# The order of the score matmuls of a differential attention: all high parts and then all low parts, or tile by tile

## The chip, the cores and the metric

The kernel runs on one core of a Trainium2 chip. The metric is the device time of one execution in microseconds (us); the median of three runs is taken. One more execution was recorded by the hardware profiler.

## What is computed

One inference step of a backbone of two layers. Each layer projects 1024 latent and 128 context tokens (1152 in all) of width 1024, feeds three parallel branches (a gated linear recurrence, a differential attention, a Fourier mixing), merges them and projects back. The change lies in the attention branch. For each of 4 heads there are two softmaxes (m = 0, 1), whose weighted difference multiplies the values:

```python
def block(q_blk):                       # 128 queries at a time
    s = jnp.einsum('bqhmd,bkhmd->bhmqk', q_blk, k).astype(jnp.float32)
    p = jax.nn.softmax(s, axis=-1)
    w = (p[:, :, 0] - lam * p[:, :, 1]).astype(v.dtype)
    return jnp.einsum('bhqk,bkhe->bqhe', w, v)
```

The width of a query or key is DH_B = 64. Latent queries see 1024 latent and 128 cached keys (1152); context queries see the 128 context keys.

## The kernel before

The kernel is written engine by engine, each engine with its own list of instructions, and the engines wait for one another by counters. The order on TensorE is therefore that of the code below. For each layer it is: projections of the recurrence and its chunks, then for each attention head its projections and the scores stage, and after the last head the output gates, merges, the Fourier branch and the last projection. The loop over heads runs two heads in one pass.

Products are made in a split precision. An operand x is held as a high part in the fp32r type and a low part x - high(x), and a product is the sum of high x high, low x high and high x low. In `product` (L327), which makes all large projections, these are three matmuls of 128 rows (128 partitions of contraction) by 384 columns in a row, with the weights w_hi, w_lo, w_hi, into one bank of PSUM.

For the scores, the contraction is only 64 wide, so the first two terms share one matmul. `b_qs[:, m]` holds the high part of the queries of softmax m in its own 64 partitions and the low part in the other 64; `b_kh[:, m]` holds the high part of the keys in both. The 128-row matmul at L551 gives high x high plus low x high. The 64-row matmul at L553 multiplies the high queries (`b_qs[rows, m]`) by the low keys (`b_kl[rows]`) and adds to the same bank. The queries are the stationary operand, the keys the moving one.

The scores stage of a head goes over nine blocks i of 128 queries, eight latent ones and one of the context (i = CTX = 8). `scores(i, m)` fills three banks of PSUM with 128 x 384 scores each (NT = 3 tiles; a context block has one tile of 128 columns), and has one wait at its beginning (L542: the exponential of block i - 1 has read these banks) and one increment, `b_sc`, at its last matmul. After it VectorE takes the greatest of a row (`greatest`, L1246), ScalarE the exponential (L911, `exponentials`) into `b_p`, VectorE the difference of the two softmaxes (L1253 to L1258, `weights`). TensorE transposes these weights in groups of three (`transposed`, L525) into two banks that take turns, ScalarE copies them to `b_wt` (L891), and TensorE multiplies them by the values (`values`, L536), 18 matmuls for two blocks. The order of these on TensorE is written out:

```python
for i in range(CH):
    scores(i, 0)
    if i % 2 == 0 and i >= 4:
        values(i - 3)
    if i >= 2:
        transposed(i - 2, 0)
        transposed(i - 2, 1)
    scores(i, 1)
    if i >= 2:
        transposed(i - 2, 2)
```

A head has 16 calls of `scores` with three tiles and 2 with one. Ahead of the first, TensorE waits for the values of the head, which ScalarE copies (L882 counts them).

Of the kernel before, what the change touches and what calls it, by code (L numbers as in the profile page):

```python
# [26 lines left out]
P = 128  # L27
# [4 lines left out]
T = T_LAT + T_CTX  # L32
# [6 lines left out]
TILE = 384  # L39
NT = T // TILE  # L40
CH = T // P
CL = T_LAT // P
CTX = CL
# [24 lines left out]
def mixer_kernel(nc, x_in, w_full, w_half, ada_w, params, squares, masks, rope, dft_t, dft_c,  # L68
# [125 lines left out]
    with ctx:  # L194
        ps = ctx.enter_context(nc.psum_tensor("ps", [P, 8, 512], F32))
# [123 lines left out]
        def _(pe):  # L319
# [67 lines left out]
            with pe.Fori(0, DEPTH) as l:  # L387
# [87 lines left out]
                with pe.Fori(0, HEADS // 2) as hp:  # L475
                    for hh in range(2):
# [63 lines left out]
                        def scores(i, m):  # L540
                            if i:
                                pe.wait_ge(b_exp, a * 18 + (2 * i + m - 1))  # L542
                            rows = slice(m * DH_B, (m + 1) * DH_B)
                            qs = slice(i * P, (i + 1) * P)
                            if i == CTX:
                                tiles = [(slice(T, T + P), ps[:, 3 * m, 0:P])]
                            else:
                                tiles = [(slice(t * TILE, (t + 1) * TILE), ps[:, 3 * m + t, 0:TILE])
                                         for t in range(NT)]
                            for ks, o in tiles:  # L550
                                pe.matmul(o, b_qs[:, m, qs], b_kh[:, m, ks], start=True, stop=False)  # L551
                            for ks, o in tiles:
                                mm = pe.matmul(o, b_qs[rows, m, qs], b_kl[rows, ks], start=False, stop=True)  # L553
                            mm.then_inc(b_sc, 1)

# [11 lines that stand above are left out]
# [21 lines left out]
                with pe.Fori(0, HEADS // 2) as gp:  # L588
                    for s in range(2):
                        project(l * NBLK + (gp * 2 + (C0 + s)), s)  # L590
                    for s in range(2):
# [7 lines left out]
                        for d2 in range(4):  # L599
                            pe.wait_ge(c_out, g1 * 3)  # L600
                            for dd in range(2):
                                re, im, tab = parts[2 * d2 + dd]
                                o = ps[:, 3 + d2, dd * 256:(dd + 1) * 256]
# [8 lines left out]
                        for d in range(CH):  # L612
                            o = ps[:, 3 + d // 4, (d % 4) * P:(d % 4 + 1) * P]
# [857 lines left out]
```

## Time and profile before

| | |
|---|---|
| runs | 3603.62, 3609.23, 3603.75 us; median 3603.75 |
| profiled execution | 3603.62 us, of which the span from the first to the last instruction is 3600.8 us |
| TensorE matmul busy | 3324.8 us, 92% of the span |
| VectorE, ScalarE, GpSimd busy | 1289.1, 1127.0 and 657.6 us |
| mean granted TensorE clock | 0.951 of full speed |

In the rows of a profile PE is TensorE (PEld its weight loads, PEq its sequencer), DVE is VectorE, ACT is ScalarE, POOL is GpSimd and SP is SyncE. L553 is line 553 of the kernel. A shape such as 64\*128 64x384 is that of the stationary operand and of the moving one. Matmuls are pipelined: the record of one ends after the next has begun, so the time that a matmul takes from its engine is the distance of two starts, and not the duration of a record. A timeline joins neighbouring instructions of one kind into one row with their count.

### The profile page before, as it was taken

Reading aid. Unit: us, or ns where it says so; the run is one execution under the profiler, and the core shown is the slowest. Engines: PE = TensorE matmul, PEld = TensorE weight load, DVE = VectorE, ACT = ScalarE, POOL = GpSimd, SP = SyncE. Lnnn points to the kernel's source line nnn. Section 1 sums busy time; section 2 is a strip of 40 time slices with the busy share of each in tenths; the row PEclk is TensorE's granted clock in tenths of the full one; section 3 lists DMA queues with packets and bytes.
Section 4 is the critical chain, followed back from the end, with each engine's and each line's share of the span. In section 5 each row is a group of like instructions: output and inputs, shape, how many; then the busy total and the mean of one; then the engine's idle time right before and its main releaser. Section 6 shows DMA issues by size and latency. Waiting matters only on the chain.

```text
span 3600.8 us, 48234 instructions
## 1 busy us (share of the span) xinstructions
PE 3324.8 (92%) x18040; PEld 3023.3 (84%) x18040; DVE 1289.1 (36%) x1787; ACT 1127.0 (31%) x1987; POOL 657.6 (18%) x404
## 2 busy tenths in 40 slices
PE   6789888999999999999988988899999999999999
PEld 2389888777779999999978888877767899999998
DVE  0254345644562022212225345544465311221231
ACT  1333333544454110221123333354354511012111
POOL 0011211110012222223211211111001122222321
PEclk9899999889899999999999999989889999999999
DMA  7200000000000111101320100000000011110132
GB/s 313 107 31 26 32 23 30 23 33 26 21 19 27 41 38 47 53 27 42 135 96 26 33 22 21 31 33 33 20 14 33 18 41 40 42 54 28 44 113 100
DMA packets 49371, 174.25 MB, mean 48 GB/s; under 512 B 5168, under 2 KB 12336, under 8 KB 45744
## 3 DMA queue, kind: packets, MB, share of 16 engines
q1 hardware_dynamic: 28800, 92.29, 7.9%
q10 hardware_dynamic: 20400, 79.63, 5.8%
q8 instruction: 114, 1.87, 0.2%
q14 instruction: 57, 0.47, 0.0%
HBM read 146.20 MB, written 25.69 MB: 48 GB/s over the span
## 4 chain that ended last, share of the span: by engine, by line
PE 82%; DVE 6%; issue 4%; ACT 4%; DVEq 2%; ACTq 2%; DMA 0%
PE ps L327 58%; PE ps L536 4%; PE ps L553 3%; PE ps L376 2%; PE ps L551 2%; PE ps L425 2%; PE ps L525 2%; DVE stat L1246 1%; PE ps L358 1%; DVEq L1120 1%; PE ps L487 1%; PE ps L604 1%; PE ps L495 1%; ACTq L768 1%; ACT a_at L765 1%
## 5 line engine op out<-in xcount | busy, mean ns | idle before, releaser
L327 PE MATMUL ps<-h_hi,w_hi 128*128 128x384 f32 x3648 | 1242.3, 341 | 60.1 <-DVE h_lo L1073 31.2
L327 PE MATMUL ps<-h_hi,w_lo 128*128 128x384 f32 x3648 | 1225.0, 336 | 0.0
L327 PE MATMUL ps<-h_lo,w_hi 128*128 128x384 f32 x3648 | 1224.5, 336 | 0.0
L327 PEld LDWEIGHTS ps<-h_hi,w_hi 128*128 128x128 f32 x3648 | 689.5, 189 | 73.2 <-issue 50.3
L294 POOL CAST w_hi<-w_raw 128x1024 fp32r<-128x1024 f32 x200 | 188.7, 944 | 2890.5 <-PE ps L327 2875.6
L327 PEld LDWEIGHTS ps<-h_hi,w_lo 128*128 128x128 f32 x3648 | 689.4, 189 | 4.6 <-issue 1.9
L327 PEld LDWEIGHTS ps<-h_lo,w_hi 128*128 128x128 f32 x3648 | 689.0, 189 | 0.0
L296 POOL TENSOR_TENSOR w_lo<-w_raw,w_hi 128x1024 fp32r<-128x1024 f32 x200 | 468.6, 2343 | 16.0
L1246 DVE TENSOR_REDUCE stat<-ps 128x1 f32<-128x1152 f32 x144 | 176.3, 1236 | 132.5 <-PE ps L553 131.8
L1287 DVE TENSOR_TENSOR m_p<-ps,m_g 128x384 f32<-128x384 f32 x96 | 53.5, 558 | 438.9 <-PE ps L327 438.9
L942 ACT ACTIVATE m_g<-ps 128x384 f32<-128x384 f32 x144 | 70.9, 492 | 437.5 <-PE ps L327 437.2
L911 ACT ACTIVATE b_p<-ps,stat 128x1152 f32<-128x1152 f32 x144 | 162.0, 1126 | 127.5 <-DVE stat L1246 126.3
L327 PE MATMUL ps<-y_lo,w_hi 128*128 128x384 f32 x576 | 192.4, 334 | 0.0
L327 PE MATMUL ps<-y_hi,w_hi 128*128 128x384 f32 x576 | 192.4, 334 | 0.0
L327 PE MATMUL ps<-y_hi,w_lo 128*128 128x384 f32 x576 | 192.4, 334 | 0.0
L425 PE MATMUL ps<-a_q,a_km 128*128 128x128 f32 x1008 | 148.3, 305 | 29.1 <-ACT a_km L736 25.5
L425 PEld LDWEIGHTS ps<-a_q,a_km 128*128 128x128 f32 x1008 | 137.5, 208 | 42.4 <-DVE a_q L1118 26.5
L551 PE MATMUL ps<-b_kh,b_qs 128*128 128x384 f32 (+1 forms) x400 | 136.9, 458 | 32.0 <-ACTq L882 21.8
L536 PE MATMUL ps<-b_wt,b_v 128*128 128x256 f32 (+1 forms) x592 | 147.3, 404 | 12.3 <-ACT b_wt L891 12.3
L536 PEld LDWEIGHTS ps<-b_wt,b_v 128*128 128x128 f32 x592 | 116.6, 203 | 39.1 <-ACT b_wt L891 18.1
L553 PE MATMUL ps<-b_kl,b_qs 64*128 64x384 f32 (+1 forms) x400 | 138.5, 460 | 0.0
L551 PEld LDWEIGHTS ps<-b_kh,b_qs 128*128 128x128 f32 x400 | 85.5, 249 | 55.6 <-ACT b_p L911 28.6
(197 smaller groups left out, 3560.5 us busy)
## 6 DMA issues: line engine op xcount, KB each, us to landing
w_raw<-in_w_full SPq DMA_DIRECT2D x152, 512.0 KB, 3.3
ada_slabs<-in_ada_w ACTq DMA_DIRECT2D x16, 1536.0 KB, 8.3
w_raw<-in_w_half SPq DMA_DIRECT2D x48, 256.0 KB, 2.6
x_res<-x_keep ACTq DMA_DIRECT2D x2, 4608.0 KB, 15.3
x_keep<-X ACTq DMA_DIRECT2D x16, 576.0 KB, 2.8
out_x_new<-X ACTq DMA_DIRECT2D x16, 576.0 KB, 4.1
b_rope<-in_rope ACTq DMA_DIRECT2D x8, 1024.0 KB, 4.9
X<-in_x_t ACTq DMA_DIRECT2D x1, 4608.0 KB, 17.2
```

The source lines that it names most:

```text
L294: pool.tensor_copy(w_hi[:, slot, 0:kt, :], raw).then_inc(w_hi_done, 1)
L296: pool.tensor_tensor(w_lo[:, slot, 0:kt, :], raw, w_hi[:, slot, 0:kt, :].bitcast(F32), ALU.subtract).then_inc(w_split, 1)
L327: mm = pe.matmul(ps[:, t, 0:TILE], w[:, slot, k, :], r[:, k, cols], start=(k == 0 and i == 0), stop=(k == kt - 1 and i == 2))
L376: mm = pe.matmul(ps[0:2, n, :], cond[:, k, :], slabs[:, s % 6, n * 512:(n + 1) * 512], start=(k == 0), stop=(k == KD - 1))
L425: mm = pe.matmul(o, a_km[:, lev % 2, cs], both_ways(a_q2, c, 1 << lev), start=True, stop=True)
L525: mm = pe.transpose(o[:, c * P:(c + 1) * P], b_p[i % 3][:, 0, kt * P:(kt + 1) * P], ident)
L536: mm = pe.matmul(o[:, 0:wide], b_v[:, vt, :], b_wt[:, kt, 0:wide], start=(kt == 0), stop=(kt == CH - 1 or i == CTX))
L551: pe.matmul(o, b_qs[:, m, qs], b_kh[:, m, ks], start=True, stop=False)
L553: mm = pe.matmul(o, b_qs[rows, m, qs], b_kl[rows, ks], start=False, stop=True)
L911: act.activation(dst, src, ACT.Exp, bias=stat[:, i % 3, m:m + 1], accum_out=stat[:, i % 3, 2 + m:3 + m]).then_inc(b_exp, 1)
L942: act.activation(m_g[:, t, :], ps[:, t, 0:TILE], ACT.Sigmoid).then_inc(tile_free[t], 1)
L1246: dve.tensor_reduce(stat[:, i % 3, m:m + 1], src, AX.X if i == CTX else AX.XY, ALU.max, negate=True).then_inc(b_max, 1)
```

## The change

The two loops over the tiles of one call become one: for each tile the 128-row matmul and then the 64-row matmul that adds to the same bank. The list of slices and banks is worked out inside the loop.

```diff
-                            if i == CTX:
-                                tiles = [(slice(T, T + P), ps[:, 3 * m, 0:P])]
-                            else:
-                                tiles = [(slice(t * TILE, (t + 1) * TILE), ps[:, 3 * m + t, 0:TILE])
-                                         for t in range(NT)]
-                            for ks, o in tiles:
+                            for t in range(1 if i == CTX else NT):
+                                ks = slice(T, T + P) if i == CTX else slice(t * TILE, (t + 1) * TILE)
+                                o = ps[:, 3 * m + t, 0:ks.stop - ks.start]
                                 pe.matmul(o, b_qs[:, m, qs], b_kh[:, m, ks], start=True, stop=False)
-                            for ks, o in tiles:
                                 mm = pe.matmul(o, b_qs[rows, m, qs], b_kl[rows, ks], start=False, stop=True)
                             mm.then_inc(b_sc, 1)
```

## Rows read from the trace of the kernel before

**Rows 1.** The page: busy time of each engine, and the chain by engine.

```profile
PE 3324.8 (92%) x18040; PEld 3023.3 (84%) x18040; DVE 1289.1 (36%) x1787; ACT 1127.0 (31%) x1987; POOL 657.6 (18%) x404
...
PE 82%; DVE 6%; issue 4%; ACT 4%; DVEq 2%; ACTq 2%; DMA 0%
```

**Rows 2.** The page's groups: count, busy us, mean ns, idle before.

```profile
L551 PE MATMUL ps<-b_kh,b_qs 128*128 128x384 f32 (+1 forms) x400 | 136.9, 458 | 32.0 <-ACTq L882 21.8
...
L553 PE MATMUL ps<-b_kl,b_qs 64*128 64x384 f32 (+1 forms) x400 | 138.5, 460 | 0.0
```

**Rows 3.** Timeline of TensorE over the second head: start and duration in us.

```profile
783.50 0.77 PE L551 MATMUL ps<-b_kh,b_qs 128*128 128x384 f32 x3 [2.72 <-ACTq L882]
...
785.17 1.33 PE L551 MATMUL ps<-b_kh,b_qs 128*128 128x384 f32 x3
786.43 1.33 PE L553 MATMUL ps<-b_kl,b_qs 64*128 64x384 f32 x3
...
817.53 0.77 PE L551 MATMUL ps<-b_kh,b_qs 128*128 128x384 f32 x3
818.23 0.79 PE L553 MATMUL ps<-b_kl,b_qs 64*128 64x384 f32 x3
818.94 0.55 PE L525 MATMUL ps<-sq_c,b_p 128*128 128x128 f32 x3
...
843.34 0.31 PE L551 MATMUL ps<-b_kh,b_qs 128*128 128x128 f32 x1
843.58 0.33 PE L553 MATMUL ps<-b_kl,b_qs 64*128 64x128 f32 x1
843.83 0.88 PE L525 MATMUL ps<-sq_c,b_p 128*128 128x128 f32 x6
```

**Rows 4.** Windows over heads 1, 2 and 4: engines' busy us, granted clock, DMA.

```profile
668.70:728.00 59.30, 55.33 (x226) 40.21 (x226) 41.83 (x54) 32.65 (x62) 0.41 (x1) 0.80 0.03 9
783.50:846.00 62.50, 58.56 (x226) 42.46 (x226) 41.69 (x54) 32.62 (x62) 0.39 (x1) 0.75 0.03 9
...
1024.70:1082.00 57.30, 52.35 (x226) 37.69 (x226) 41.92 (x54) 32.64 (x63) 0.42 (x1) 0.86 0.03 10
```

**Rows 5.** Timeline of TensorE in a projection, at 1.2 and at 2.4 GHz.

```profile
3479.53 0.52 PE L327 MATMUL ps<-h_lo,w_hi 128*128 128x384 f32 x1
3479.85 0.52 PE L327 MATMUL ps<-h_hi,w_hi 128*128 128x384 f32 x1
...
3485.28 0.33 PE L327 MATMUL ps<-h_hi,w_lo 128*128 128x384 f32 x1
3485.45 0.33 PE L327 MATMUL ps<-h_lo,w_hi 128*128 128x384 f32 x1
```

**Rows 6.** Timeline in narrow windows: the three L551 of one call singly.

```profile
674.08 0.69 PE L551 MATMUL ps<-b_kh,b_qs 128*128 128x384 f32 x1 [0.28 <-ACT b_p L911]
...
674.57 0.52 PE L551 MATMUL ps<-b_kh,b_qs 128*128 128x384 f32 x1
...
674.88 0.52 PE L551 MATMUL ps<-b_kh,b_qs 128*128 128x384 f32 x1
675.34 0.69 PE L553 MATMUL ps<-b_kl,b_qs 64*128 64x384 f32 x1
```

**Rows 7.** TensorE's waits over the span: us in total, times, longest us.

```profile
PE ps L525 <- ACT b_wt L891: 13.0, 32, 0.6
...
PE ps L551 <- ACT b_p L911: 10.2, 34, 0.7
```

**Rows 8.** Timeline: first and last L551 of head 1 and of head 4.

```profile
668.73 1.30 PE L551 MATMUL ps<-b_kh,b_qs 128*128 128x384 f32 x3 [2.73 <-ACTq L882]
...
725.26 0.31 PE L551 MATMUL ps<-b_kh,b_qs 128*128 128x128 f32 x1
...
1024.75 1.30 PE L551 MATMUL ps<-b_kh,b_qs 128*128 128x384 f32 x3 [2.72 <-ACTq L882]
...
1078.99 0.31 PE L551 MATMUL ps<-b_kh,b_qs 128*128 128x128 f32 x1
```

## The prediction

> **What bounds the kernel now.** I read the page's busy shares and its chain first. TensorE is busy in 92% of the span and carries 82% of the chain that ended last [rows 1], so a microsecond added to TensorE's own stream reaches the end unless TensorE was waiting there anyway. The changed lines are the two matmuls of the attention scores, L551 and L553, 400 records each [rows 2]. There are as many weight loads as matmuls in the page (18040 each, [rows 1]): a weight load is issued for every matmul, whether or not the weights repeat, so the old order saved no load that the new one has to pay.
>
> Next the timeline of TensorE. In the scores stage of one head [rows 3], a call of `scores` is three matmuls of 128 rows (L551) and three of 64 rows (L553). Two things are to be seen. The clock: the first nine calls of this head take 1.26 us for each three, the later seven some 0.70 us. The windows give the granted clock as 0.75 on average over this head, 0.80 and 0.86 over heads 1 and 4 [rows 4]; it is at 0.50, which is 1.2 GHz, for the slow part and at 1.00, 2.4 GHz, for the rest. And an excess: three matmuls in a row take more than three times the pace of one. The pace of a 384-column matmul that follows another of the same row count is 0.32 us at 1.2 GHz and 0.17 us at 2.4 GHz, although each of these has other weights than the one before it and some return to a bank just written [rows 5]. Inside a three of the scores stage the pace is the same 0.32 us (674.57 to 674.88), but the first of the three, begun right after a change of row count, takes 0.49 us to the second (674.08 to 674.57), and the last takes 0.46 us until the first of the next three starts (674.88 to 675.34) [rows 6].
>
> **The price of one change of row count.** At 1.2 GHz a three lasts 1.26 us (785.17 to 786.43, and 674.08 to 675.34) where three at pace last 0.96: I take the excess as 0.295 us, since the trace's decimals put the threes between 1.25 and 1.26. At 2.4 GHz a three of 64-row matmuls lasts 0.71 us (818.23 to 818.94) where three at pace last 0.52: 0.19 us [rows 3, 5]. Each three has one entry and one exit, so this is the price of one full change (half going in, half coming out). What else changes there? Weights and moving tile change at every projection matmul too and cost nothing [rows 5]; an accumulation into a bank written before is there as well. What is left is 128 rows against 64. The rule of the Trainium skill that bears on it is in TensorEngine Tiling (Array Packing), Key Properties: changing the tiling mode, and not only the tile, drains TensorE. By that rule the new order drains at every matmul, and the rows above, 0.19 and 0.30 us at each place where 128 rows meet 64, agree with it.
>
> Does the price hold when each matmul stands alone between two changes, as it will? The context tile (i = 8) already runs so: one L551, one L553, then transposes. Its 64-row matmul of 128 columns lasts 0.25 us to the next start (843.58 to 843.83) [rows 3]. With 256 more columns at 2.4 GHz (0.107 us) that makes 0.36 us, and pace plus price is 0.173 + 0.19 = 0.36 us. The two ways agree. At 1.2 GHz no such lone matmul is in the trace; there I take 0.32 + 0.295 = 0.615 us. The bound from below is that entry and exit overlap when they meet, so that only the smaller half is paid (0.09 us at 2.4 GHz and 0.13 us at 1.2 GHz); from above, the slow price everywhere. I take the full price, since the lone matmul of the context tile is the nearest row. The Trainium skill's page TensorE: Matmul & The Clock Gate, Single matmul latency, puts a lone matmul at (219 + N)/1.2 ns cold and (398 + N)/2.4 ns warm; for N = 384 that is an estimate of 502 and 326 ns, and by it the switches would add about 85 us and not the 124 us below.
>
> **The change part by part.** It removes no instruction and adds none: 800 matmuls, the same operands, the same columns, the same waits and the same single increment after the last one. The list of tiles is replaced by arithmetic at build time, which is no work on the chip. Only the order differs: hi, hi, hi, lo, lo, lo becomes hi, lo, hi, lo, hi, lo. A call had two changes of row count (into the 64-row matmuls, and out of them to a transpose, a value matmul or the next call, all of 128 rows); now it has six. The context call has one tile and stays as it is. So 4 more changes in each of 16 calls in each of 8 heads: 512.
>
> How many at which clock: the windows give the slow time of a head as 2 x (1 - clock) x length, 31 us in head 2, 24 in head 1, 16 in head 4 [rows 4]. Counted in the timeline, that is nine calls in head 2 and in head 3, eight in head 1, six in head 4, and layer 2 repeats the four. That is 64 slow and 64 fast. 64 x 4 x 0.295 = 75.5 us, and 64 x 4 x 0.19 = 48.6 us: together 124 us of TensorE time.
>
> What hides some of it: TensorE's waits in this stage. It waits 10.2 us in 34 places for the exponential of the previous block (L551 on L911) and 13.0 us in 32 places for a bank that ScalarE reads (L525 on L891) [rows 7]. A longer call for the one softmax covers the reduction and exponential of the other, so I take all of the first away and half of the second: 17 us. All of both would be 23 us. VectorE and ScalarE can't take over as the bound: over head 2 they are busy 41.7 and 32.6 of 62.5 us [rows 4], and their work doesn't grow. Behind the last scores of a head nothing of the next head waits except TensorE itself, so nothing gives the rest back: its added time moves all later work by as much. The weight blocks of the next projection come in earlier relative to their use, and were not waited for here.
>
> **The clock.** The slow stretch of a head begins after TensorE's wait of 2.7 us ahead of the first scores [rows 3] and goes on for 16 to 31 us of calls with two changes of row count each. A projection, whose matmuls follow one another without a gap, was out of it after 6 us (the rows at 3479 are slow, those at 3485 fast, [rows 5]). In heads 2 and 3 the clock rises only under the first 18 value matmuls, which come after the ninth call and have no gap and no change of rows; in heads 1 and 4 it rose before, among the calls. With a gap at every matmul of a call I expect no such early rise: heads 1 and 4 become like head 2. First to last L551 is 59.84 us in head 2, 56.53 in head 1, 54.24 in head 4 [rows 3, 8], so 3.3 + 5.6 = 8.9 us a layer, 17.8 for two, and 8 more calls pay the slow price instead of the fast one: 8 x 4 x 0.105 = 3.4 us. Together 21 us. After the rise I expect it to hold, as the calls at 2.4 GHz are already broken up by waits of 0.3 to 0.6 us without a fall.
>
> **The sum.** The profiled execution took 3603.62 us (span 3600.8), within 0.2 us of the median of the runs, 3603.75. 3603.6 + 75.5 + 48.6 - 17 + 21 = 3732 us, 3.6% slower.
>
> **Rivals.**
> - The full price and the clock's pattern as now: the same sum without the 21 us, 3711 us. It shares the mechanism of the forecast and lies in its range. Both together: 0.66, own range 3700 to 3755.
> - Entry and exit overlap in lone matmuls, and only the smaller half is paid: 64 x 4 x 0.13 + 64 x 4 x 0.09 = 56 us, less 17 of waits, 3643 us, with the clock's 21 us 3664. For it: 64-row and 128-row weight loads might run while the drain goes on. Against: the context tile. 0.13.
> - The clock falls again, or stays low, in the second half of each head, as there is now a gap at every matmul. Seven calls a head at 3.7 instead of 2.2 us: 56 x 1.5 = 84 us, with the transposes between them, which double too (some 20 us), 3835 us; for half of it some 3785. Against: the stretch with waits today does not fall. 0.09.
> - A change costs more when they come in every matmul, by up to a third: 3732 + 41 = 3773 us. 0.05.
> - On the other side, not slower: the longer calls close the waits of 0.28 us and TensorE counts as busy through its drains, so the clock stays at 2.4 GHz from the first calls. A head's slow stretch of 24 to 31 us would then shrink by some 4 to 7 us even with the new changes in it (nine calls of 2.2 us, transposes and the first values are about 24 us), which cancels the 4 to 6 us that the fast half of the head gains: about 3602 us. It decides only if the slow clock vanishes altogether. Against: calls with a third of the changes run at the slow clock today. 0.04.
> - The change does nothing: the delay belongs to something that occurs once in a call whatever the order, such as the return to the first bank. Then 3604 us. Against: the exit to transposes (818.94, other bank, other data) costs the same as the entry. 0.03.
>
> **How the numbers follow.** Likeliest 3732 us. The range goes from 3685 us, between the half price and the unchanged clock, to 3775 us, which takes in the dearer change: about 0.72 plus the parts of the neighbouring cases that fall inside, some 0.8. Two per thousand is about what a measurement of this kernel can tell from no change. Slower by more than that: all cases but the last two, 0.93; the same 0.04; faster 0.03.
>
> **What would show it.** In the profile after: still 400 records each of L551 and L553, and alternating in the timeline one by one; starts some 0.36 us apart at 2.4 GHz and 0.61 us at 1.2 GHz; a call of 2.2 and 3.7 us; the wait of L551 for L911 gone; nine slow calls in every head; VectorE's wait for L553 longer by the same amount as the head. I am wrong in the price if neighbours start 0.26 or 0.45 us apart, wrong in the cause if they start 0.17 and 0.32 us apart, and wrong on the clock if its average over a head is far from 0.7.

## The result and the profile after

The changed kernel is slower: 3742.6 us (median of four runs, 3739.4 to 3745.5) against 3606.5 us of the kernel before in the same comparison, a ratio of 1.037 with a 95% interval of 1.035 to 1.039. The profiled span went from 3600.8 to 3736.7 us. The change renumbers the lines: L551 and L553 of before are L548 and L549 of after, and behind them L911 is L907, L1246 is L1242, L891 is L887.

The page after, its busy times and three groups, and below them the group of the page before that belongs to L1242:

```profile
PE 3474.5 (93%) x18040; PEld 3057.8 (82%) x18040; DVE 1288.7 (34%) x1787; ACT 1128.3 (30%) x1987; POOL 657.8 (18%) x404
...
L1242 DVE TENSOR_REDUCE stat<-ps 128x1 f32<-128x1152 f32 x144 | 177.5, 1237 | 272.0 <-PE ps L549 272.0
...
L548 PE MATMUL ps<-b_kh,b_qs 128*128 128x384 f32 (+1 forms) x400 | 224.9, 562 | 21.8 <-ACTq L878 21.8
L549 PE MATMUL ps<-b_kl,b_qs 64*128 64x384 f32 (+1 forms) x400 | 227.0, 568 | 0.0
```

```profile
L1246 DVE TENSOR_REDUCE stat<-ps 128x1 f32<-128x1152 f32 x144 | 176.3, 1236 | 132.5 <-PE ps L553 131.8
```

The counts are those of [rows 1, 2], to the instruction. VectorE, ScalarE and GpSimd have the same work; only TensorE is busy longer, by 150 us, and the two changed lines account for it (136.9 and 138.5 us became 224.9 and 227.0; records of neighbours overlap, so the lines grow by more than the engine). VectorE's wait for the last matmul of a call grew from 131.8 to 272.0 us, about as much as the stages grow (below).

The timeline of TensorE in the first head after, at the slow and at the fast clock, and across the end of a call; each matmul is a row now, since neighbours are of different kinds:

```profile
667.62 0.66 PE L548 MATMUL ps<-b_kh,b_qs 128*128 128x384 f32 x1 [2.73 <-ACTq L878]
...
668.82 0.69 PE L548 MATMUL ps<-b_kh,b_qs 128*128 128x384 f32 x1
669.44 0.69 PE L549 MATMUL ps<-b_kl,b_qs 64*128 64x384 f32 x1
...
711.38 0.42 PE L548 MATMUL ps<-b_kh,b_qs 128*128 128x384 f32 x1
711.74 0.44 PE L549 MATMUL ps<-b_kl,b_qs 64*128 64x384 f32 x1
712.10 0.44 PE L548 MATMUL ps<-b_kh,b_qs 128*128 128x384 f32 x1
...
713.58 0.55 PE L525 MATMUL ps<-sq_c,b_p 128*128 128x128 f32 x3
713.89 0.42 PE L548 MATMUL ps<-b_kh,b_qs 128*128 128x384 f32 x1
...
721.83 5.84 PE L536 MATMUL ps<-b_wt,b_v 128*128 128x256 f32 x18
...
737.69 4.15 PE L536 MATMUL ps<-b_wt,b_v 128*128 128x256 f32 x18 [0.26 <-ACT b_wt L887]
```

Starts are 0.62 us apart at 1.2 GHz and 0.37 us at 2.4 GHz, where matmuls with equal row counts stand 0.32 and 0.17 us apart [rows 5]. A call takes 2.2 us at the fast clock (711.38 to 713.58). By the medians of all calls that lie at one clock, a call went from 1.425 to 2.200 us at the fast clock and from 2.515 to 3.682 us at the slow one.

The trace also shows what TensorE does in the extra time. The matmuls that follow those at 669.44 and at 714.24, with their weight loads (PEld):

```profile
670.05 0.29 PEld L548 LDWEIGHTS ps<-b_kh,b_qs 128*128 128x128 f32 x1 [0.33 <-issue]
670.05 0.69 PE L548 MATMUL ps<-b_kh,b_qs 128*128 128x384 f32 x1
...
714.61 0.19 PEld L548 LDWEIGHTS ps<-b_kh,b_qs 128*128 128x128 f32 x1 [0.19 <-issue]
714.61 0.44 PE L548 MATMUL ps<-b_kh,b_qs 128*128 128x384 f32 x1
```

Each load starts together with its own matmul. That is so for 768 of the 800 score matmuls after and for only 272 of 800 before, where nearly all the others have their weights loaded during the matmul ahead of them. The load of a lone matmul lasts 0.285 us at the slow clock and 0.186 us at the fast one, nearly the extra distance of two starts (0.30 and 0.20 us). So the number of loads is the same, but the new order no longer hides them. That the load is the whole price is argued from these nearly equal lengths; no run changes the length of a load.

The windows over heads 1 and 2 after, columns as in [rows 4], and over 3.4 us in the fast half of head 1:

```profile
667.60:743.10 75.50, 73.57 (x214) 44.15 (x214) 40.88 (x49) 30.66 (x57) 0.39 (x1) 0.71 0.02 7
801.00:876.30 75.30, 73.36 (x214) 44.10 (x214) 40.88 (x49) 30.62 (x56) 0.40 (x1) 0.71 0.02 7
...
722.00:725.40 3.40, 3.40 (x9) 2.66 (x10) 3.25 (x5) 2.01 (x4) 0.00 (x0) 0.50 0.01 2
```

Before, the heads differed, with clocks of 0.80, 0.75 and 0.86; now these two have 0.71, as has head 4, and all eight last 74 to 76 us from their first to their last score matmul, where they took 54.5 to 60.1 us. The third window shows a thing that the kernel before did not have: the clock falls to 0.50 once more in the fast half, and 18 value matmuls take 5.84 us there instead of the 4.15 us of the next such group. Such a fall of 3.4 us comes in all eight heads.

TensorE's waits over the whole span after:

```profile
PE ps L525 <- ACT b_wt L887: 9.0, 32, 0.3
```

No row is left in which a score matmul waits for the exponential (10.2 us in [rows 7]), and the wait for a free bank went from 13.0 to 9.0 us.

Where the time is. I summed the distances between the starts of neighbouring TensorE instructions over the eight scores stages, waits apart. The stages took 462.8 us before and 601.2 us after, 138.4 us more. The calls of `scores` account for 139.6 us of it (256.1 to 395.7), the value matmuls for 17.3 us (106.2 to 123.5, all of it clock), transposes for -3.9 us and waits for -14.5 us (29.8 to 15.3). All that lies outside the stages is 2.5 us shorter.

### The profile page after: what moved, and what is told of

Its sections match the earlier page's. It is cut to its first block, busy times and chain, and to the rows that moved or that the text cites. A ratio compares the mean times of both kernels' runs of the same rounds, so it can differ in the third digit from the quotient of the medians.

```text
span 3736.7 us, 48234 instructions
## 1 busy us (share of the span) xinstructions
PE 3474.5 (93%) x18040; PEld 3057.8 (82%) x18040; DVE 1288.7 (34%) x1787; ACT 1128.3 (30%) x1987; POOL 657.8 (18%) x404
## 4 chain that ended last, share of the span: by engine, by line
PE 84%; DVE 5%; issue 4%; ACT 4%; DVEq 2%; ACTq 2%; DMA 0%
PE ps L327 56%; PE ps L549 5%; PE ps L536 4%; PE ps L548 4%; PE ps L376 2%; PE ps L525 2%; PE ps L425 2%; PE ps L358 1%; DVEq L1116 1%; PE ps L487 1%; PE ps L600 1%; PE ps L495 1%; ACT a_at L761 1%; ACTq L764 1%; DVE a_at L1124 1%
## 5 line engine op out<-in xcount | busy, mean ns | idle before, releaser
L1242 DVE TENSOR_REDUCE stat<-ps 128x1 f32<-128x1152 f32 x144 | 177.5, 1237 | 272.0 <-PE ps L549 272.0
L548 PE MATMUL ps<-b_kh,b_qs 128*128 128x384 f32 (+1 forms) x400 | 224.9, 562 | 21.8 <-ACTq L878 21.8
L549 PE MATMUL ps<-b_kl,b_qs 64*128 64x384 f32 (+1 forms) x400 | 227.0, 568 | 0.0
L907 ACT ACTIVATE b_p<-ps,stat 128x1152 f32<-128x1152 f32 x144 | 162.1, 1126 | 213.0 <-DVE stat L1242 211.8
L548 PEld LDWEIGHTS ps<-b_kh,b_qs 128*128 128x128 f32 x400 | 97.8, 244 | 102.3 <-issue 102.3
L549 PEld LDWEIGHTS ps<-b_kl,b_qs 64*128 64x128 f32 x400 | 95.1, 238 | 103.5 <-issue 102.3
L536 PE MATMUL ps<-b_wt,b_v 128*128 128x256 f32 (+1 forms) x592 | 164.6, 439 | 12.3 <-ACT b_wt L887 12.3
```

The source lines that it names most:

```text
L536: mm = pe.matmul(o[:, 0:wide], b_v[:, vt, :], b_wt[:, kt, 0:wide], start=(kt == 0), stop=(kt == CH - 1 or i == CTX))
L907: act.activation(dst, src, ACT.Exp, bias=stat[:, i % 3, m:m + 1], accum_out=stat[:, i % 3, 2 + m:3 + m]).then_inc(b_exp, 1)
L1242: dve.tensor_reduce(stat[:, i % 3, m:m + 1], src, AX.X if i == CTX else AX.XY, ALU.max, negate=True).then_inc(b_max, 1)
```

## The experiments

Eight kernels were run, all timed against the kernel before on the chip that they ran on. Theory A: what costs is the change between a matmul of 128 rows and one of 64. Theory B: what costs is to alternate, be it the moving tile or the bank that is written again at once. Theory C, on the clock: the slow stretch comes from the wait ahead of the first scores and from the gaps between matmuls.

**1. 128 rows everywhere, order of before (grp128).**

```diff
-    mm = pe.matmul(o, b_qs[rows, m, qs], b_kl[rows, ks], start=False, stop=True)
+    mm = pe.matmul(o, b_qs[:, m, qs], b_kl[:, ks], start=False, stop=True)
```

> The kernel before with one edit: the second matmul of a tile takes all 128 rows (b_qs[:, m] and b_kl) instead of 64, so it also adds the product of the low parts of the other half, a term of rounding size that the reference does not have in that form. Order as before (three, then three). If the price belongs to the change between 64 and 128 rows: starts within a call 0.17 us apart at 2.4 GHz and 0.32 us at 1.2 GHz without exception, a call 1.04 and 1.92 us, and two changes fewer in each of 128 calls: 64 x 2 x 0.295 + 64 x 2 x 0.19 = 62 us of TensorE time, of which part turns into waits for the exponential in blocks 0 to 2: 3545 to 3575 us against 3604. If the price belongs to the switch between the two products (other moving tile, return to the first bank) and not to the rows: no gain, 3600 to 3608 us.

Measured: 3551.8 us, ratio 0.985 (0.983 to 0.987). Its timeline at the fast clock, a pair of threes:

```profile
805.74 0.78 PE L551 MATMUL ps<-b_kh,b_qs 128*128 128x384 f32 x3
806.36 0.69 PE L553 MATMUL ps<-b_kl,b_qs 128*128 128x384 f32 x3
806.88 0.49 PE L525 MATMUL ps<-sq_c,b_p 128*128 128x128 f32 x3
```

The three matmuls of the low keys now last 0.52 us to the transpose, three times the pace, where the same three in 64 rows last 0.71 us [rows 3]. Nothing else differs in them: same tiles, same banks, same order, same next instruction. That is the price of one change, 0.19 us, taken away by itself.

The time came out inside the expected range, but the call did not come out as expected: 1.15 us at 2.4 GHz and 2.07 us at 1.2 GHz by the medians, instead of 1.04 and 1.92. The three of L551 above still last 0.62 us instead of 0.52. They stand behind transposes or a wait, and there the first score matmul is some 0.09 us late at the fast clock whatever the row counts: in the kernel before, whose transposes and L551 have 128 rows too, it is as late. Its weight load is not done ahead there either: in this run too it starts no more than 0.03 us before the matmul. So taking both changes out of a call gave 0.28 and 0.45 us, and not twice the price of one (0.38 and 0.59), and the 62 us expected of the calls become 64 x 0.28 + 64 x 0.45 = 47 us, an estimate from these medians.

The stages say where the gain of this run comes from. From the first to the last score matmul of each head they took 411.8 us instead of 462.8, 51 us less. The calls gave 74.6 us (256.1 to 181.5), of which 47 are the changes and 28 are left for calls that now run at 2.4 GHz; value matmuls gave 12.1 us, transposes 8.8, and the waits took back 44.6 us (29.8 to 74.4). The time that TensorE's work in the stages spent at 1.2 GHz fell from 197 to 55 us.

**2. 128 rows everywhere, order of after (alt128).** The same edit in the changed kernel.

> The changed kernel with the same edit: 128 rows in the second matmul as well (the same extra term of low parts), tile by tile. If the price belongs to the row count: the order is then free, this run equals grp128 within 0.3% (3545 to 3575 us) and starts are 0.17 and 0.32 us apart. If alternating itself costs (same bank in the next matmul, other tile in each): starts 0.37 and 0.62 us apart as in the changed kernel and some 3735 us; anything between says that both have a part.

Measured: 3550.2 us, ratio 0.984 (0.983 to 0.986). Timeline of it at the slow clock and at the fast one:

```profile
669.25 0.53 PE L548 MATMUL ps<-b_kh,b_qs 128*128 128x384 f32 x1
669.26 0.34 PEld L549 LDWEIGHTS ps<-b_kl,b_qs 128*128 128x128 f32 x1
669.58 0.53 PE L549 MATMUL ps<-b_kl,b_qs 128*128 128x384 f32 x1
...
712.41 0.34 PE L548 MATMUL ps<-b_kh,b_qs 128*128 128x384 f32 x1
712.59 0.34 PE L549 MATMUL ps<-b_kl,b_qs 128*128 128x384 f32 x1
```

With equal rows the order is free: the two orders differ by 1.6 us in their medians, inside either one's spread, and starts are 0.32 and 0.17 us apart although tile and accumulation alternate just as in the changed kernel. The weight load for the matmul at 669.58 starts at 669.26, during the matmul before it. Theory B is out: it asked for 3735 us here.

**3. Four changes in a call (four_changes).**

```diff
+SEQ = ((("hi", 0), ("lo", 0), ("hi", 1), ("hi", 2), ("lo", 1), ("lo", 2)), (("hi", 0), ("lo", 0)))
...
-    for t in range(1 if i == CTX else NT):
+    for kind, t in SEQ[i == CTX]:
...
+        if kind == "hi":
+            pe.matmul(o, b_qs[:, m, qs], b_kh[:, m, ks], start=True, stop=False)
+        else:
+            mm = pe.matmul(o, b_qs[rows, m, qs], b_kl[rows, ks], start=False, stop=True)
```

> The dose: order hi0 lo0 hi1 hi2 lo1 lo2, nothing left out, four changes of row count in a call instead of two (before) or six (after). By a price per change: 256 changes more than before, 128 calls x 2 x (0.295 or 0.19), half of the 124 us of the forecast, less waits and with part of the clock's term: 3660 to 3685 us, and the call 1.8 us at 2.4 GHz and 3.1 us at 1.2 GHz. If lone matmuls cost something of their own beyond the change, the two lone ones of a call stand 0.37 us apart and the sum is not halfway; if all that matters is that hi and lo of one bank follow each other directly, one such pair of three gives a third: about 3650 us.

Measured: 3666.8 us, ratio 1.018 (1.016 to 1.021). Timeline at the slow clock:

```profile
671.67 1.01 PE L553 MATMUL ps<-b_kh,b_qs 128*128 128x384 f32 x2
672.60 1.01 PE L555 MATMUL ps<-b_kl,b_qs 64*128 64x384 f32 x2
673.54 0.69 PE L553 MATMUL ps<-b_kh,b_qs 128*128 128x384 f32 x1
674.16 0.69 PE L555 MATMUL ps<-b_kl,b_qs 64*128 64x384 f32 x1
674.77 1.01 PE L553 MATMUL ps<-b_kh,b_qs 128*128 128x384 f32 x2
```

A pair takes 0.93 to 0.94 us and a lone one 0.61 to 0.62 us. Together with the threes of 1.26 us [rows 3] this is one straight line: n matmuls of one row count between two changes take n x 0.32 + 0.30 us, for n = 1, 2 and 3. The price belongs to the change, and a lone matmul pays all of it and no more. The times of the whole kernel rise with the changes: none in a call (runs 1 and 2) gave 3551 us, two 3604 to 3607, four 3667, six 3743. They are not the price alone, since TensorE's work at 1.2 GHz in the stages rises with them: 55, 197, 261 and 348 us.

**4. The wait filled, in the changed kernel (after_filled).**

```diff
+NDUM = 3
...
     mm.then_inc(b_vtr, 1)
+    pe.wait_ge(b_rs_s, a * 6 + 6)
+    for _ in range(NDUM):
+        pe.matmul(ps[:, 3, :], ident, sq_c[:, :, :].rearrange("p a b -> p (a b)"), start=True, stop=True)
     pe.wait_ge(b_lo, a + 1)
```

> The changed kernel with three matmuls of constants (512 columns, f32, 0.86 us each at 2.4 GHz) in the 2.7 us in which TensorE waits ahead of the first scores of a head, into a bank that is free; nothing is left out. It tests the clock's term. If the slow stretch comes from that wait: the granted clock stays at 1.00 into the calls, nine calls of 3.7 us become 2.2, with the transposes and the first values 13 to 17 us a head, so 3610 to 3640 us. If the calls with six changes bring the clock down by themselves: slow again within 10 us and no more than a third of that gain, 3690 to 3745 us. With no effect at all of the filling: 3740 us, up to 3750 if it delays the first scores.

Measured: 3717.3 us, ratio 1.032 (1.030 to 1.033), so 25 us less than the changed kernel, where a clock held at 2.4 GHz was expected to bring at least 100. Its timeline at the start of head 1, and the windows on both sides of the fall:

```profile
665.83 2.74 PE L507 MATMUL ps<-sq_c 128*128 128x512 f32 x6
668.72 0.41 PE L553 MATMUL ps<-b_kh,b_qs 128*128 128x384 f32 x1 [0.15 <-ACTq L883]
```

```profile
665.80:672.10 6.30, 6.15 (x18) 2.71 (x16) 2.16 (x2) 2.74 (x6) 3.30 (x1) 1.00 0.34 103
672.20:706.20 34.00, 34.00 (x70) 18.53 (x71) 19.69 (x25) 14.31 (x24) 0.00 (x0) 0.50 0.00 0
```

The wait is gone (2.73 us became 0.15), the first calls run at 2.4 GHz, and 3.5 us later the clock falls all the same and stays down for 34 us, in which TensorE has a record under way in every microsecond. So the wait is not needed for the stretch at 1.2 GHz: the clock falls in the midst of calls that follow one another without a wait, and it stays low during them. That the calls themselves bring it down is what is left, and argued only.

**5. The wait filled, in the kernel before (before_filled).** The same three matmuls.

> The kernel before with the same three matmuls of constants in the wait ahead of the first scores; nothing is left out. In the changed kernel so filled the first calls ran at 2.4 GHz and the clock fell 3.5 us into them. If calls with two changes bring it down too: slow again within some 7 us of the first call and 3585 to 3606 us. If the fall before came from the wait alone and two changes a call can hold the clock: 1.00 through the stage, the slow stretches of 24 to 31 us gone, 3545 to 3575 us.

Measured: 3597.3 us (six runs, 3584.8 to 3612.3), ratio 0.997 (0.994 to 0.999). The time is as expected for calls that bring the clock down. The clock fell later but fell: in head 1 it was at 1.00 for 10 us from the first call, longer than the 7 us expected, and then at 0.50 for 10 us, in head 2 it fell 4 us into the calls and stayed for 27 us. The windows:

```profile
669.50:679.80 10.30, 7.58 (x33) 4.93 (x34) 6.93 (x8) 3.94 (x6) 0.37 (x1) 1.00 0.14 51
679.90:690.00 10.10, 8.80 (x29) 6.29 (x27) 8.06 (x11) 5.99 (x10) 0.00 (x0) 0.50 0.00 0
781.80:785.60 3.80, 2.92 (x12) 1.85 (x12) 2.19 (x2) 0.88 (x1) 0.39 (x1) 1.00 0.42 140
785.70:812.90 27.20, 26.53 (x72) 19.06 (x73) 19.39 (x24) 13.33 (x24) 0.00 (x0) 0.50 0.00 1
```

So it falls without the wait in calls with two changes too, in all eight heads.

**6. 64 rows everywhere, one half (all64).**

```diff
-    pe.matmul(o, b_qs[:, m, qs], b_kh[:, m, ks], start=True, stop=False)
+    pe.matmul(o, b_qs[rows, m, qs], b_kh[rows, m, ks], start=True, stop=False)
```

> The changed order, with the first matmul of a tile cut to 64 rows too (b_qs[rows, m] and b_kh[rows, m]): it leaves out the product of the low queries and the high keys. All matmuls of a call then have 64 rows in the same half. If only the change costs: starts 0.17 and 0.32 us apart within a call, changes left only where transposes, values or the other softmax's half meet a call, at most two in a call: 3570 to 3605 us. If 64 rows cost in themselves, whatever comes before: starts 0.37 and 0.62 us apart for both lines and some 3740 us. By the clock's part, 64-row calls without gaps should leave the slow clock sooner than the calls of before did.

Measured: 3652.1 us, ratio 1.012 (1.011 to 1.014): outside what I expected. The timeline at the slow clock, of one call at the fast clock, and three windows:

```profile
669.31 0.69 PE L548 MATMUL ps<-b_kh,b_qs 64*128 64x384 f32 x2
...
673.59 0.69 PE L548 MATMUL ps<-b_kh,b_qs 64*128 64x384 f32 x1 [1.99 <-ACT b_p L907]
...
716.65 0.55 PE L525 MATMUL ps<-sq_c,b_p 128*128 128x128 f32 x3 [0.31 <-ACT X L896]
717.13 0.43 PE L548 MATMUL ps<-b_kh,b_qs 64*128 64x384 f32 x1
717.41 0.34 PE L549 MATMUL ps<-b_kl,b_qs 64*128 64x384 f32 x1
717.59 0.33 PE L548 MATMUL ps<-b_kh,b_qs 64*128 64x384 f32 x1
```

```profile
668.70:699.30 30.60, 26.83 (x83) 21.34 (x84) 21.48 (x25) 14.21 (x24) 0.31 (x1) 0.50 0.05 17
709.70:713.00 3.30, 3.30 (x10) 2.42 (x9) 2.99 (x5) 2.13 (x3) 0.00 (x0) 0.50 0.01 2
723.30:730.00 6.70, 6.65 (x17) 5.18 (x18) 4.75 (x7) 2.53 (x6) 0.00 (x0) 0.50 0.01 1
```

The matmuls went as theory A says: 0.17 us apart inside a call, so 64 rows cost nothing of their own. The calls took 220 us over all stages instead of 256. Three things took back more than that.

- **The change that was left.** It now falls at the entry of a call, between 128-row transposes and 64-row matmuls, and shows on the transposes: three of them take 0.48 us to the next start (716.65 to 717.13) where the changed kernel, whose call begins with 128 rows, has 0.31 us (713.58 to 713.89). Transposes took 91.5 us instead of 70.6, and 17.7 of the 20.9 us are the distance from the last transpose to the call.
- **The waits.** They went from 29.8 to 55.1 us. Where two calls follow each other directly, they use the two halves of the partitions and run side by side (the pair at 669.31); TensorE then waits 1.99 us for the exponential.
- **The clock.** It was at 1.2 GHz for 30.6 us from the first call on and fell once or twice more in every head. The value matmuls, which have no part in the edit, took 135.2 us instead of 106.2.

Run 2 has the same distance of starts in 128 rows, and there the clock left 1.2 GHz after 3.4 us:

```profile
668.50:671.90 3.40, 3.40 (x11) 3.40 (x12) 1.12 (x1) 0.00 (x0) 0.37 (x1) 0.50 0.46 154
672.00:682.00 10.00, 5.53 (x29) 4.03 (x28) 8.15 (x12) 5.65 (x9) 0.00 (x0) 1.00 0.00 0
682.20:685.40 3.20, 3.20 (x13) 2.98 (x12) 3.12 (x3) 1.91 (x5) 0.00 (x0) 0.50 0.00 0
```

In the second of these windows the matmuls are busy for only 5.53 of 10 us and the clock holds; only then does it fall, for 3.4 us. So gaps alone (theory C) do not tell which stage runs slow; calls made of 64-row matmuls, in part or in whole, are what the slow stretches of 10 us and more in the scores stage have in common. It is no more than that: runs 6 and 2 differ in their waits too, as TensorE was busy in all of the first 3.4 us in run 2, and in run 6 for 3 us and then idle for 2.

**7. Two halves in turn (two_halves).**

```diff
+    other = slice((1 - m) * DH_B, (2 - m) * DH_B)
+    order = [0] if i == CTX else [0, 1, 2]
+    for step in range(2):
+        for t in order:
...
+            r = other if t == 1 else rows
+            mm = pe.matmul(o, b_qs[r, m, qs], b_kh[r, m, ks], start=step == 0, stop=step == 1)
```

> All six matmuls of a call have 64 rows, but tile 1 takes the other half of the partitions than tiles 0 and 2 (b_qs[other] and b_kh[other] instead of [rows]); both matmuls of a tile are the high one, so the low keys are left out and tile 1 has the wrong product. It keeps the row count and changes the half four times in a call. If only the count (the mode) costs and not the half: starts no further apart than in the run with one half, 3570 to 3605 us, or closer, if two halves can run side by side. If the price belongs to the half as well: four changes more in a call, starts of 0.37 and 0.62 us at them, about 3665 to 3740 us.

Measured: 3585.2 us, ratio 0.994 (0.992 to 0.995), as expected for a price of the row count alone. Timeline in a narrow window at the start of a call, and over whole calls at the slow clock:

```profile
712.89 0.44 PE L552 MATMUL ps<-b_kh,b_qs 64*128 64x384 f32 x2 [0.61 <-ACT b_p L910]
```

```profile
682.14 1.65 PE L552 MATMUL ps<-b_kh,b_qs 64*128 64x384 f32 x6
683.72 1.54 PE L525 MATMUL ps<-sq_c,b_p 128*128 128x128 f32 x6
```

Two matmuls on different halves and different banks are recorded within 0.44 us, the length of one: they run side by side. Six take 1.58 us to the next instruction at the slow clock, with the changes into and out of the call, where six one after another would last 6 x 0.32 + 0.30 = 2.2 us. Four of the six share one half, and 4 x 0.32 + 0.30 is just the 1.58 us: the two on the other half take no time of their own. A change of half is therefore no change of the kind that costs. The Trainium skill says it in the same list as the draining rule (TensorEngine Tiling (Array Packing), Key Properties): tiles are independent, and different ones may load weights and multiply at the same time. The trace agrees.

**8. 128 rows and the filled wait (grp128_filled).** The edits of runs 1 and 4 together.

> 128 rows everywhere, grouped, and the filled wait. Without changes of row count the clock left its slow level after 3.4 us, and TensorE then waits for the exponentials (47 us in all). So there is little to gain: the first block's calls shorter by 0.9 us each, of which the chain of reduction and exponential gives back only the first: 3540 to 3552 us against 3551. If the clock now never falls in the stage, 3530 us.

Measured: 3547.9 us, ratio 0.983 (0.981 to 0.984), the fastest kernel here by its median, though its interval overlaps that of run 1. What is left in both is the other side: TensorE now waits for the exponential, as the waits of run 1 show. The clock was at 1.2 GHz for less time than in run 1, but not never: six heads have 3.4 or 6.8 us at 1.2 GHz and two have none.

```profile
PE ps L551 <- ACT b_p L911: 47.2, 50, 1.7
```

## Why the prediction held, and where it did not

The forecast was 3732 us with a range of 3685 to 3775; 3742.6 was measured, and the profiled execution took its span of 3736.7 us and some 3 us around it. Point by point:

- **TensorE's stream sets the end.** Held. 138.4 us more in the stages became 135.9 us more in the span.
- **The price is that of a change between 128 and 64 rows, 0.19 and 0.295 us.** Held, in cause and in size. A call grew by 0.78 us at the fast clock and 1.17 us at the slow one, where four changes were to make 0.76 and 1.18. Runs 1 and 2 take the row change away in either order and the price with it, run 3 gives the dose, run 6 shows that 64 rows alone cost nothing. The remark that the old order saves no load that the new one has to pay is right for the number of loads and missed what the trace shows: at a change the load is no longer hidden behind the matmul before. The rival "something that occurs once in a call" falls with runs 2 and 3.
- **A lone matmul pays the full price.** Held: 0.37 us for the 0.36 us worked out from the context tile, 0.62 for 0.615. The rival of overlapping halves needed 0.26 and 0.45 us. The estimate from the Trainium skill (TensorE: Matmul & The Clock Gate, Single matmul latency), 326 and 502 ns, is below both; the measured distances decide. Two sums beside the forecast were too high. The 56 us of that rival and the 85 us by the formula add the excess of four lone matmuls and leave the old call at its full price, but the two threes go too. Six lone matmuls in place of two threes are 64 x (6 x 0.45 - 2.52) + 64 x (6 x 0.26 - 1.42) = 20 us for the rival, and 66 us for the formula by the same working.
- **512 changes, 124 us.** Held as far as it can be told apart: the calls grew by 139.6 us, of which 15.6 are left for calls that went from the fast to the slow clock.
- **Waits give back 17 us.** 14.5 us. The first part, all of the 10.2 us, came true; of the second, 4.0 us instead of 6.5.
- **The clock costs 21 us.** This is the step that missed, in size and in its reason. All heads did become alike, at some nine slow calls, as said. But "after the rise I expect it to hold" was wrong: the clock fell again in the fast half of the heads, mostly under the second group of value matmuls, at some 1.7 us a time (5.84 for 4.15). With that the term is 15.6 + 17.3 - 3.9 = 29 us, and 124 - 14.5 + 29 is the 138.4 us. Without these falls, some 14 us in eight heads, it would be 15 us, so what was forecast of it was too large and what was left out made up for it: that the sum came so near is in part luck. The rival in which the clock falls in the second half thus came true in its mechanism, and for some 3.4 us a head in place of the whole half. The reason given, a gap at every matmul, does not tell slow stages from fast ones: run 2 held 2.4 GHz for 10 us with TensorE idle for 4.5 of them, and run 6 has no gap inside its calls and yet TensorE's work in its stages was at the slow clock for 268 us, against 197 us in the kernel before. And the wait of 2.7 us, which I named as the start of the slow stretch, is not needed for it: run 4 fills it and the clock falls 3.5 us later.
- **Not slower, since the clock stays up.** Run 4 is the strongest help for this rival that was tried, and it ended at 3717 us.

Open: what in the calls with 64-row matmuls keeps the clock down, as every run that changed the row count changed TensorE's waits too; and whether the exposed weight load is all of the price, which rests on its length.

## What to carry to other kernels

Count in TensorE's stream the places where the number of contraction rows changes, and not only the matmuls: here each cost 0.19 us at 2.4 GHz, more than the 0.17 us of a 384-column matmul, and 0.30 us at 1.2 GHz, nearly the 0.32 us of one. Group matmuls of one row count, or better, give the short ones full rows with something harmless in the rest: that took away 55 us here, while the order then made no difference. And look at the granted clock of such a stage in its own right, since less work does not mean less time at the slow clock: run 6 did less arithmetic than the kernel before, spent 268 us instead of 197 us at it, and was slower.

## What the runs showed of the hardware that I had not expected

- Where the row count changes, the weight load is not done ahead: it starts within 2 ns of its own matmul and lasts 0.285 us at 1.2 GHz and 0.186 us at 2.4 GHz. Between matmuls of one row count it starts with the matmul before.
- With calls of 64-row matmuls 0.32 us apart the clock stayed at 1.2 GHz for 30.6 us; with calls of 128-row matmuls at the same distance it left after 3.4 us (runs 6 and 2, whose waits differ too).
- In the changed kernel the clock fell again under 18 gapless value matmuls, where in other heads it rises: 5.84 us for 4.15.
- Two 64-row matmuls on the two halves of the partitions, written to different banks, start together, and a call of six, four on one half and two on the other, lasted 1.58 us at 1.2 GHz (run 7).
